# Two mixer stages of a 1-core model kernel: one low half, one unit's probabilities and one set of copies issued earlier

### Which function is being tuned?

```python
for l in range(2):
    h = rmsnorm(x, attn_norm_w[l])
    z, xbc, dt_raw, sc_b, sc_c, sc_h, q, k_c, v_c, k_s, v_s, k_w, v_w, g = split(h @ w_in[l])
    # SSD: silu(conv4(xbc)), decay matrices exp(a_cs_i - a_cs_j), scan, * silu(z), rmsnorm
    y_ssd = ssd_mixer(z, xbc, dt_raw, ...)
    # short convolution, gated
    y_sc = sc_b * causal_dwconv(sc_c * sc_h, sc_conv_w[l])
    # compressed / selected / window attention: masked softmax, P @ V, gates
    y_nsa = nsa_mixer(q, k_c, v_c, k_s, v_s, k_w, v_w, g, ...)
    x = x + concatenate([y_ssd, y_sc, y_nsa], -1) @ w_out[l]
    # then the layer's gated FFN
```

### What was edited?

Three orders of issue are changed, in both layers' mixers. No instruction is added or removed, and TensorE's order stays.

- VectorE writes the low half of input panel `IN_ORDER[8]` right behind the copies of the cumulated decays, ahead of `conditions(0, 8)` (layer 0 only) and the convolutions of tiles 4 and 5.
- VectorE makes the probabilities of unit 1 and the maxima of unit 2 ahead of the first short convolution, so that both short convolutions follow each other.
- ScalarE makes the copies of unit 3 (its transposed probabilities) ahead of the root of the SSD rows' mean square.

```diff
@@ -1707,8 +1707,8 @@
                     run(h_thin[0][:, 4 + i, :], sct[:, i, :], ACT.Copy).then_inc(S("mix_high"), 1)
                 ahead(12)
                 nsa_high(0)
+                copies(3)
                 root_y()
-                copies(3)
                 high_y = take("ssd_scaled", 4)
@@ -2460,11 +2460,11 @@
                 last.then_inc(S("acs_ready"), 1)
+                in_low(8)
                 if l == 0:
                     conditions(0, 8)
                 conv(4)
                 conv(5)
-                in_low(8)
                 ck = take("cmp_kv", 1)
@@ -2570,9 +2570,9 @@
                 probs(0)
                 maxes(1)
                 in_low(12)
-                short_conv(0)
                 probs(1)
                 maxes(2)
+                short_conv(0)
                 short_conv(1)
                 probs(2)
                 maxes(3)
```

### What does the profiler show before the change?

One profiled execution on the slowest core, in us unless ns is written; L12 is line 12 of the kernel. 1 busy time (PEld: TensorE's weight loads), 2 busy tenths in 40 slices (PEclk: granted clock), 3 DMA queues, 4 the chain that ended last, 5 costly groups with the idle time before them and its releaser, 6 DMA issues.

```text
span 2361.1 us, 35455 instructions
## 1 busy us (share of the span) xinstructions
PE 2280.3 (97%) x14536; PEld 2026.4 (86%) x14536; DVE 1698.6 (72%) x2765; ACT 949.4 (40%) x1403; POOL 114.0 (5%) x77
## 2 busy tenths in 40 slices
PE   7999998899999999999989999999999999999998
PEld 6789998799998888888768888888888888879998
DVE  6779978889989858845444884784895673696774
ACT  4666635666552222235543212212321222475443
POOL 0010010010010000010001000001000001001001
PEclk9999999999999999999999999999999999999999
DMA  6435475345455545532120454454354353313543
GB/s 253 161 128 191 147 256 199 125 181 186 164 176 188 186 153 187 185 114 85 46 72 36 157 189 140 164 178 145 116 200 166 128 178 106 133 55 113 185 158 117
DMA packets 66562, 356.92 MB, mean 151 GB/s; under 512 B 7136, under 2 KB 10208, under 8 KB 42080
## 3 DMA queue, kind: packets, MB, share of 16 engines
q1 hardware_dynamic: 66400, 354.65, 43.2%
HBM read 353.57 MB, written 1.05 MB: 150 GB/s over the span
## 4 chain that ended last, share of the span: by engine, by line
PE 84%; DVE 10%; ACT 4%; issue 1%; DMA 0%; DVEq 0%; SPq 0%; ACTq 0%
PE bank L470 84%; DVE sb_w_lo L1904 3%; ACT sb_w_hi L1241 2%; DVE sb_swS L2745 1%; DVE sb_products L1915 1%; DVE sb_swP L2759 0%; DVE sb_latP L2650 0%; ACT sb_latP L1241 0%; ACT sb_nP L1241 0%; DVE sb_normed L2009 0%; ACT sb_latPT L1241 0%; DVE sb_h_lo L1986 0%; DMA sb_res<-x 0%; ACT sb_mid L1241 0%; DVE sb_rstd L1963 0%
## 5 line engine op out<-in xcount | busy, mean ns | idle before, releaser
L1904 DVE TENSOR_TENSOR sb_w_lo<-sb_raw,sb_w_hi 128x2048 fp32r<-128x2048 f32 (+3 forms) x289 | 586.9, 2031 | 153.1 <-ACT sb_w_hi L1241 150.1
L1241 ACT ACTIVATE sb_w_hi<-sb_raw 128x2048 fp32r<-128x2048 f32 (+3 forms) x289 | 492.5, 1704 | 390.3 <-PE bank L470 387.8
L470 PE MATMUL bank<-sb_h_hi,sb_w_hi 128*128 128x512 f32 (+1 forms) x1400 | 511.6, 365 | 8.1 <-DVE sb_w_lo L1904 7.0
L470 PE MATMUL bank<-sb_h_lo,sb_w_hi 128*128 128x512 f32 (+1 forms) x1400 | 507.3, 362 | 0.0
L470 PE MATMUL bank<-sb_h_hi,sb_w_lo 128*128 128x512 f32 (+1 forms) x1400 | 507.2, 362 | 0.0
L1915 DVE CUSTOM_DVE_ANT_0 sb_products<-sb_raw,sb_cond,sb_params 128x1024 f32<-128x1024 f32 x284 | 365.2, 1286 | 33.1 <-DVEq L1917 16.6
L470 PE MATMUL bank<-sb_f_hi,sb_w_hi 128*128 128x256 f32 (+1 forms) x1122 | 368.2, 328 | 4.3 <-DVE sb_w_lo L1904 3.9
L470 PE MATMUL bank<-sb_f_lo,sb_w_hi 128*128 128x256 f32 (+1 forms) x1122 | 366.4, 327 | 0.0
L470 PE MATMUL bank<-sb_f_hi,sb_w_lo 128*128 128x256 f32 (+1 forms) x1122 | 366.4, 327 | 0.0
L470 PEld LDWEIGHTS bank<-sb_h_hi,sb_w_hi 128*128 128x128 f32 x1400 | 264.0, 189 | 53.4 <-DVE sb_w_lo L1904 9.0
L470 PEld LDWEIGHTS bank<-sb_h_lo,sb_w_hi 128*128 128x128 f32 x1400 | 264.1, 189 | 41.0 <-issue 0.5
(11 more groups left out here) (304 smaller groups left out, 3251.1 us busy)
## 6 DMA issues: line engine op xcount, KB each, us to landing
sb_raw<-w_mod SPq DMA_DIRECT2D x144, 512.0 KB, 3.2
sb_raw<-w_l_up SPq DMA_DIRECT2D x44, 1024.0 KB, 4.8
sb_raw<-w_l_in SPq DMA_DIRECT2D x26, 1024.0 KB, 5.3
sb_raw<-w_l_down SPq DMA_DIRECT2D x32, 704.0 KB, 4.1
sb_raw<-w_m0a_up SPq DMA_DIRECT2D x22, 1024.0 KB, 4.8
sb_raw<-w_m0b_up SPq DMA_DIRECT2D x22, 1024.0 KB, 4.8
sb_raw<-w_m1a_up SPq DMA_DIRECT2D x22, 1024.0 KB, 4.8
sb_raw<-w_m1b_up SPq DMA_DIRECT2D x22, 1024.0 KB, 4.8
```

What stands on the lines that cost most here:

```text
L470: return nc.tensor.matmul(out, lhsT, rhs, start=start, stop=stop, skip_group_check=True)
L1241: return nc.scalar.activation(out, in_, func, **kw)
L1904: V.tensor_tensor(split_part(name, n, w_lo[s]), landed_part(name, n, raw[raw_slot(name, n)]), split_part(name, n, w_hi[s]).bitcast(F32), A ...
```

### How long did it take before?

| | |
|---|---|
| time, median of 3 runs | 2360.44 us (2360.25 to 2362.17) |
| profiled execution: its own time | 2362.87 us |
| profiled execution: span of the trace | 2361.1 us |
| mean granted TensorE clock | 0.994 |
| TensorE matmul busy | 2280.3 us (97%) |
| VectorE busy | 1698.6 us (72%) |
| ScalarE busy | 949.4 us (40%) |
| chain that ended last | TensorE 84%, VectorE 10%, ScalarE 4% |

### What happened to the run time?

The edit hardly moved the run time (-0.21%).

| | before | after |
|---|---|---|
| time, median of 13 executions | 2360.44 us (2359.3 to 2362.55) | 2356.06 us (2354.62 to 2357.03) |
| ratio of after to before | | 0.9979, 95% interval 0.9972 to 0.9986 |
| profiled execution: its own time | 2362.87 us | 2356.61 us |
| span of the trace | 2361.1 us | 2354.8 us |
| mean granted TensorE clock in it | 0.994 | 0.996 |

The kernel is 4.4 us (0.19%) faster by the medians, and 5.0 us by the means (2360.87 and 2355.90 us), which is what the ratio of 0.9979 says. The two traces differ by 6.3 us, more than either. A wait in brackets is the idle time of the engine ahead of that instruction.

A forecast was written before the change was run, and what follows sets the result against it. TensorE, 97% busy, was taken to bound the kernel. Gains of 2.6 + 0.15 + 1.8 = 4.5 us, less a little for waits that come up later, gave 2356.2 us, range 2353.8 to 2359.6.

The forecast's parts named there:

- Low half first, first mixer: First mixer's convolution stage: 2.14 us wait goes, about 1.1 us comes before condition tiles; with 1.5 us of clock, 2.6 us.
- The clock: Behind the first mixer's old wait: granted clock 0.61 for 4.4 us; half the wait probably doesn't lower it, another 1.5 us.
- Low half first, second mixer: Second mixer, before 410.39: the 1.44 us wait goes but moves to the next low half; about 0.15 us stays.
- Mixers' ends: Copies before the root: 1.33 us wait goes, TensorE waits for scaled rows' low halves instead; 0.9 us each mixer, 1.8 both.
- its way to the other side: Both mixers: shifted idle times make TensorE's clock fall in a new place, 3 us each, and the root comes later; about 2362 us.

### Why was the prediction right, and where it was not?

The prediction was 2356.2 us, a gain of 4.2 us; measured were 2356.06 us, a gain of 4.4 us (ratio 0.9979, 0.9972 to 0.9986). The main cause of the gain is that TensorE, on whose program order the kernel's end hangs, comes through two places sooner. One is the start of the first mixer, where it won 2.86 us: 1.37 us of waits, because the low half of the ninth input panel comes before TensorE asks for it, and 1.49 us because the granted clock no longer falls behind that wait. The other is the end of the second mixer, where it won 0.78 us (probabilities and copies first). From the first place to the end of the second mixer the change won 3.4 us in the traces. The rest of the measured difference lies behind the mixers. The total came out nearly as forecast, but two of the steps didn't, and a part of the agreement is luck.

**Low half first, first mixer: right in sum, 2.6 us forecast and 2.86 measured.** The forecast took the old wait of 2.14 us away and put a new one of about 1.1 us ahead of the condition tiles, 1.1 us net; the new wait came with 0.96 us. Behind the old wait the granted clock was 0.61 over 4.4 us, and the forecast counted 1.5 us for that. The stretch from the two small products of the hidden layer, just ahead of the condition tiles, to the transposes behind the last input panel took 20.78 us before and 17.92 after. In traces of kernels with the same 2.14 us wait and full clock behind it, it took 19.29 us. So the clock was worth 1.49 us and the waits 1.37 us. With only the low half moved the kernel took 2358.61 us, ratio 0.9988 (0.9979 to 0.9997), and the stretch took the same 17.92 us.

**The clock: the right size, but not a property of the wait.** The forecast said that a wait of half the length probably doesn't lower the clock. It stayed full behind the 0.96 us wait in all three traces that have it. But behind the old wait it didn't always fall either: in six traces, two of the kernel before and four of variants that are the same up to that point, TensorE had the same wait of 2.14 us behind the same instructions; in three of them the granted clock then fell to 0.5, that is from 2.4 to 1.2 GHz, for a time, and in three it stayed at 1.0. The length of the wait doesn't decide this alone, and what does stays open. So the 1.49 us are a gain only in executions that would have lost them, and that the forecast could count all of it is luck of the trace that it was read from. The Trainium skill, "TensorE: Matmul & The Clock Gate", section "What's actually happening", states that the monitor's window runs freely, and that the same kernel therefore has a different number of matmuls at the low clock from run to run, at its start. These traces show the like in mid-kernel: 9.16 us in one and 7.66 us in another between the same two instructions.

**Low half first, second mixer: right.** Forecast were 0.15 us, since the wait for a low half would come back one panel later. The wait of 1.44 us is one of 1.31 us ahead of the next panel, and the stretch took 15.04 us instead of 15.18. With the low half moved in this mixer alone the kernel took 2360.38 us, ratio 0.9999 (0.9989 to 1.0008).

**Mixers' ends: the step that failed, 0.9 us in each forecast, 0.78 us and 0.06 us measured.** The forecast's mechanism was that the wait for the copies goes and one for the low halves of the scaled rows takes its place, since their root now stands behind the copies. That came. VectorE gave the probabilities of unit 1 about 0.8 us earlier (from the flips, TensorE's transposes of the probabilities, of unit 0 to those of unit 1: 7.59 us instead of 8.41) and lost 0.5 us of it until the flips of unit 3 (13.92 instead of 13.39), because the two short convolutions then stand in front of unit 2. The wait for the copies (1.33 us) gave way to one of 0.67 us for the low halves of the scaled rows. The root itself started 0.88 us later, counted from the flips of unit 0, but VectorE's reciprocal behind it only 0.06 us, since before the change VectorE was still busy when the root was done. In the second mixer that left 0.78 us. In the first mixer the clock fell from 128.0 to 131.4 and took back 0.7 us: the last part, from the flips of unit 3 on, took 28.47 us against 27.76 in the second mixer, with the same work. It fell behind a wait for probabilities that had become longer (2.63 us instead of 2.10), but that isn't shown to be the cause: with only the low half moved the wait was 2.10 us as before, and the clock fell there too. The forecast had no term for this; as its way to the other side it priced such a fall at 3 us a mixer, and the traces show 0.1 to 1.8 us. With the copies alone a mixer won 0.40 us, and with the probabilities too 0.78 us; the probabilities alone weren't measured.

**Behind the mixers: not in the forecast, and only in part explained.** The first traces of before and after differ by 3.25 us in a stage that the change doesn't touch. Most of that is within what one kernel shows: a second trace of the unchanged kernel took 1864.0 us there instead of 1866.8, with a granted clock of 0.96 instead of 0.87 between 1205 and 1245 us, and the changed kernel took 1863.55. But the medians differ by 4.4 us and the means of the 13 executions by 5.0 us, where the traces account for 3.4 us up to the end of the second mixer. For the remaining 1.0 to 1.6 us, one reading is that the later stage, reached about 3 us earlier, has half-clock stretches less often; a pure delay of 3.03 us behind the second mixer should then have cost the changed kernel 4 to 5 us. It took 2358.82 us, ratio 0.9996 (0.9987 to 1.0005), between that and the cost of the delay alone, and in its trace the stage was longer by 3.06 us, the delay alone. This stays open, and with it how much of the agreement the forecast owes to chance: it had no term for this stage, and by the steps that it did have, the measured sum is 3.8 us instead of its 4.5.

### What carries over to other kernels?

When an instruction is moved ahead on an engine, list what now stands behind it and when each of its readers asks for it: here eight small tiles of 0.2 us each, pushed back by 2.2 us, cost 0.96 us of the 2.14 us won. Making four of them first took that wait away (the stretch then took 16.89 us instead of 17.92), though the kernel's time, 2356.25 us, didn't show it. A wait that is taken away on an engine that runs late may only move to the next thing that this engine owes, as the 1.44 us did in the second mixer; follow the order to the second reader before a gain is counted. Time lost to a fallen clock behind a wait is not a property of that wait: look at a second trace before it goes into a sum, and compare stages between the same instructions, because spans of one kernel differed here by 2.5 us. A reference kernel whose executions form groups has a median that moves with their shares: the kernel before took 2360.44, 2362.13 and 2360.15 us in three sets of runs, so a variant is compared with executions from its own set.

### What did the runs show of the hardware?

- The clock behind equal waits. With the same 2.14 us wait of TensorE behind the same work, the granted clock fell in three traces and stayed full in three. In five traces, four of them of kernels without that wait, a half-clock stretch stood at the end of the first mixer instead. There it cost between 0.1 us (with only the low half moved: 28.34 us against 28.24 from the flips of unit 3 on) and 1.0 us (with only probabilities and copies moved: 28.79 us against 27.78 in the second mixer). In two traces one stood at the end of the second mixer: it cost 1.8 us in one with the instructions of the kernel before (51.88 us against 50.04), and 1.0 us in the one with four condition tiles made first (50.26 us against 49.26).
- ScalarE's copies didn't need a table of their own: moved ahead of the root they ran under the table that the exponentials had used, and the single load of 1.28 us stayed right ahead of the root (465.69 to 466.97, the root from 466.98). The Trainium skill, "ScalarE: Activation LUTs", section "Table sets: the hidden batching unit", states that cheap functions such as copy are in every set; the trace agrees, with one load there as before. The move therefore put the load behind the copies, and the root came about 0.9 us later after the flips of unit 0 than before (466.98 against 441.99, and 468.37 against 444.26).
